# Channel vectors from ACT's queue, an early root table and an earlier first scaling, in a hybrid decoder layer

**Trace summary.** The page is one execution under the profiler, slowest core; times in us unless marked ns, Lnnn a source line. Parts: engine busy times, 40 slices in busy tenths (PEclk is TensorE's granted clock), DMA queues, the critical chain, the costliest instruction groups (busy, mean ns, idle before and its releaser), DMA issues.

```text
span 1547.6 us, 21067 instructions
## 1 busy us (share of the span) xinstructions
PE 1475.5 (95%) x6887; PEld 1016.1 (66%) x6887; DVE 1228.2 (79%) x1136; ACT 996.3 (64%) x796; POOL 378.9 (24%) x309
## 2 busy tenths in 40 slices
PE   5989989996999999999999999999999999999995
PEld 5866654454666666666766766666666766666662
DVE  4233454336899999999999999999999999999995
ACT  4234333232677777777777777777777777777773
POOL 3002222001222222223332222222223333222221
PEclk9999999996999999999999999999999999999997
DMA  8301002517899999999999999999999999999954
GB/s 297 105 6 46 10 1 108 198 48 279 312 371 367 376 375 361 373 375 371 367 352 377 361 387 369 372 376 364 367 372 363 377 368 367 360 387 362 388 195 143
DMA packets 92873, 454.73 MB, mean 294 GB/s; under 512 B 11358, under 2 KB 11728, under 8 KB 60080
## 3 DMA queue, kind: packets, MB, share of 16 engines
q1 hardware_dynamic: 84320, 432.37, 73.0%
q0 software_dynamic: 8528, 22.04, 6.4%
HBM read 438.93 MB, written 20.12 MB: 297 GB/s over the span
## 4 chain that ended last, share of the span: by engine, by line
PE 80%; DVE 2%; ACT 1%; DMA 1%; issue 0%; POOL 0%; POOLq 0%; ACTq 0%; DVEq 0%
PE bank L709 70%; PE bank L672 4%; PE bank L703 3%; PE bank L724 1%; PE bank L564 1%; PE bank L661 0%; DMA sum_rows<-misc,row_idx 0%; PE bank L697 0%; PE bank L651 0%; DVE ring L1431 0%; PE bank L621 0%; DVE res L1425 0%; DMA ring<-sum_rows 0%; ACT ring L1002 0%; DVE parts L1348 0%
## 5 line engine op out<-in xcount | busy, mean ns | idle before, releaser
L709 PE MATMUL bank<-parts 128*96 128x512 f32 x3072 | 993.1, 398 | 2.2 <-ACT misc L954 2.2
L1200 DVE TENSOR_TENSOR low<-ring,parts 128x2048 fp32r<-128x2048 f32 x384 | 870.4, 2288 | 73.7 <-ACT parts L908 73.7
L908 ACT ACTIVATE parts<-ring 128x2048 fp32r<-128x2048 f32 x384 | 738.7, 1924 | 276.1 <-PE bank L709 276.0
L709 PEld LDWEIGHTS bank<-parts 128*96 128x96 f32 x3072 | 498.7, 162 | 223.5 <-issue 15.8
L709 PE MATMUL bank<-low,parts 128*96 128x512 f32 x1536 | 608.7, 396 | 0.0
L709 PEld LDWEIGHTS bank<-low,parts 128*96 128x96 f32 x1536 | 249.2, 162 | 99.1
L1534 POOL DMA_INDIRECT misc<-ffn_rows,tok_idx x32 | 79.8, 2493 | 644.3 <-DVE tok_idx L1290 644.3
L553 PE MATMUL bank<-parts 128*128 128x512 f32 (+4 forms) x888 | 152.3, 331 | 6.6 <-DVE misc L1091 3.2
L553 PEld LDWEIGHTS bank<-parts 128*128 128x128 f32 (+1 forms) x888 | 129.8, 192 | 32.0 <-DVE parts L1046 9.5
L1557 POOL DMA_INDIRECT gate_rows_sb<-gate_rows,gate_idx x32 | 88.0, 2750 | 25.0 <-POOL gate_idx L1554 25.0
L1046 DVE TENSOR_TENSOR parts<-ring,parts 128x512 fp32r<-128x512 f32 x40 | 28.4, 709 | 67.6 <-ACT parts L812 67.6
(11 more groups left out here) (208 smaller groups left out, 874.9 us busy)
## 6 DMA issues: line engine op xcount, KB each, us to landing
ring<-in_w_gu_dram SPq DMA_DIRECT2D x256, 1024.0 KB, 7.4
ring<-in_w_down_dram SPq DMA_DIRECT2D x128, 1024.0 KB, 7.1
ring<-in_w_in_dram SPq DMA_DIRECT2D x6, 2048.0 KB, 9.2
ring<-in_w_out_dram SPq DMA_DIRECT2D x1, 4096.0 KB, 12.8
res<-in_x_dram SPq DMA_DIRECT2D x4, 512.0 KB, 5.2
sum_rows<-misc SPq DMA_DIRECT2D x4, 512.0 KB, 12.4
ffn_rows<-ring SPq DMA_DIRECT2D x4, 512.0 KB, 3.9
ring<-sum_rows SPq DMA_DIRECT2D x4, 512.0 KB, 4.9
```

Source lines behind the costliest of these rows:

```text
L709: mm = pe.matmul(out_bank[0:SLOTS, :], lhs[:, x_half, k, :], w[:, q * 512:(q + 1) * 512], start=(start and n == 0), stop=(stop and n == 2))
L908: act.activation(stage[:, g % STAGES, :, :], src, ACT.Copy).then_inc(hi_done, step_of(it, g))
L1200: v.tensor_tensor(dst, src, stage[:, g % STAGES, :, :].bitcast(F32), ALU.subtract).then_inc(lo_done, step_of(it, g))
```

**Starting point.**

| | before |
|---|---|
| time, median of 3 runs | 1550.62 us (1549.6 to 1553.49) |
| profiled execution: its time, its span | 1549.3 us, 1547.6 us |
| TensorE busy | 1475.5 us (95%) |
| VectorE busy | 1228.2 us (79%) |
| ScalarE busy | 996.3 us (64%) |
| GpSimd busy | 378.9 us (24%) |
| chain that ended last: TensorE's share | 80% |
| of that the experts' matmuls (L709) | 70% |

**Task.**

```python
def rms_norm(x, g):
    xf = x.astype(jnp.float32)
    y = xf * lax.rsqrt(jnp.mean(xf * xf, axis=-1, keepdims=True) + RMS_EPS)
    return (y * g.astype(jnp.float32)).astype(x.dtype)

def reference(x, meta_tokens, g_mix, w_in, ...):
    meta = jnp.broadcast_to(meta_tokens[None].astype(x.dtype), (b, N_META, x.shape[-1]))
    h = jnp.concatenate([meta, x], axis=1)          # 16 + 512 rows of 1024
    ...
        n = rms_norm(h, g_mix[l])
        proj = n @ w_in[l]                          # 1024 x 3072
        q, k, v, cb, cc, cx = jnp.split(proj, cuts, axis=-1)
        ...                                         # attention, convolution, output projection
        h = h + moe(rms_norm(h, g_ffn[l]), ...)     # 32 experts, top 4
    return rms_norm(h, g_final)[:, N_META:]
```

**Modification.** The five loads of channel vectors are issued by ACT, ahead of its first wait, and no longer by SyncE (SP), where they stood between the tiles of x and the weights of the projection. ACT then takes a root of the small constant into a column of `rs` that nothing reads, ahead of the meta rows' squares. On VectorE the scaling of the first tile of x now stands ahead of the copy of the channel vectors, and the loop no longer does it.

```diff
@@ sync
             for i in range(NT):
                 sp_.dma_start(res[:, i, :], x[0, i * P:(i + 1) * P, :]).then_inc(x_in[i], 16)
 
-            for src, at_, n in ((g_mix[0], G_MIX, 8), (g_attn_out[0], G_ATT, 4), (g_conv_out[0], G_CONV, 4), (conv_b[0], CONV_B, 4)):
-                sp_.dma_start(vec_rows[at_:at_ + n, :], src.rearrange("(a b) -> a b", b=P)).then_inc(vec_in, 16)
-            sp_.dma_start(vec_rows[CONV_W:CONV_W + 12, :], conv_w[0].rearrange("t (a b) -> (t a) b", b=P)).then_inc(vec_in, 16)
             for n, kind in enumerate(LOADS):
@@ scalar
+            for src, at_, n in ((g_mix[0], G_MIX, 8), (g_attn_out[0], G_ATT, 4), (g_conv_out[0], G_CONV, 4), (conv_b[0], CONV_B, 4)):
+                act.dma_start(vec_rows[at_:at_ + n, :], src.rearrange("(a b) -> a b", b=P)).then_inc(vec_in, 16)
+            act.dma_start(vec_rows[CONV_W:CONV_W + 12, :], conv_w[0].rearrange("t (a b) -> (t a) b", b=P)).then_inc(vec_in, 16)
             act.wait_ge(eps_ready, 1)
+            act.activation(rs[:, NT + 1:NT + 2], eps_t[:, :], ACT.Sqrt)
             for n in range(NT + 1):
                 act.wait_ge(x_in[NT if n == 0 else n - 1], 16)
@@ vector
             scale_rows(0)
+            scale_rows(1)
             v.wait_ge(vec_turned, 1)
             v.tensor_copy(vecT[:, :], banks[4][:, 0:32]).then_inc(vec_ready, 1)
             v.wait_ge(vec_ready, 1)
             for n in range(NT + 1):
-                if n < NT:
+                if 1 <= n < NT:
                     scale_rows(n + 1)
                 gain_rows(n)
```

**After the run.** The kernel needs nearly the same time, 0.35% less.

| | before | after |
|---|---|---|
| median of 20 executions each | 1550.51 us (1546.82 to 1554.46) | 1545.38 us (1539.17 to 1553.08) |
| ratio, 95% interval | | 0.9965 (0.995 to 0.9979) |
| profiled execution, its span | 1549.3 us, 1547.6 us | 1542.97 us, 1541.1 us |

The kernel is faster by 5.1 us at the median. By the interval that is 3.3 to 7.8 us.

What follows compares the result with a forecast made beforehand. The prediction took the first 27 us to be bound by a chain waiting for the last channel vector, not by TensorE's throughput. It subtracted 2.7 us: 1550.6 - 2.7 = 1547.9 us, range 1545.2 to 1551.0.

Steps and rivals of the forecast that it cites:

- 2.7 us for the opening: First 27 us: vectors leave beside x, their copy ends 3.1 us earlier, near 8.4 us; 2.7 us of that is subtracted.
- nothing for all that lies behind it: Behind the opening: the shift survives; the experts' stage, 1110 us with PE busy 1109.39 us, simply begins earlier.
- well before 7 us: Opening: five issues of about 0.3 us on ACT end near 2.6 us, and the vectors land well before 7 us.
- a place in the chain: Opening: one table load and a dummy root end about 4.2 us; first tile's root near 7.2 instead of 8.45 us.
- The loss of 0.4 us: Where the first weight group lands or GpSimd stretches a VectorE scaling (1.71 instead of 0.76 us): a little is lost.
- a changed clock cost time: 110 us ahead of the experts, clock at 0.85: losing 0.05 costs some 6 us, 1554 us; slower was given 0.06.

**Why the prediction was half right.**

The main cause is the landing of the channel vectors. Loaded by SyncE behind the four tiles of x, the last of them was issued at 4.58 us and their transpose ran at 10.95 us; loaded from the queue of ScalarE (ACT) it was issued at 2.47 us and the transpose ran at 7.84 us. Everything behind it in the opening moved by the same 3.1 us, and that lead reached the long run of matmuls (26.45 to 23.36 us) and the first scores of the attention (101.18 to 98.10 us) whole. With only the loads moved, the kernel ran at 0.9967 of the time before (0.9948 to 0.9987), about the 0.9965 of the whole change; with only the early root and the new order it ran at 0.9994 (0.9973 to 1.0015); with the whole change and the copy of the vectors held back to its old place it ran at 1.0007 (0.9992 to 1.0022).

The prediction had two terms: 2.7 us for the opening, and nothing for all that lies behind it. The first was nearly right, with the right mechanism; the second failed.

**The opening: the mechanism right.** The prediction had the copy of the vectors end near 8.4 us and the first gains start near 11.4 us, 3.1 us earlier. The trace has 8.35 and 11.44 us. Two details missed: the vectors didn't land "well before 7 us" but were turned at 7.84 us, just before the first tile's scaling ended (8.02 us), so the landing still sets the copy in this trace; in a second one the transpose ran at 7.61 us and the copy came right behind the scaling. And the early root and the new order, to which it gave a place in the chain, bring 0.3 us from copy to gains once the vectors are early (3.59 us without them, 3.28 us with them), and nothing with the vectors late (3.28 us either way). The first tile's scaled rows were hardly waited for: with only the loads moved TensorE, busy with the meta rows until then, waited 0.26 us for them.

Of the 3.1 us, 2.1 is the earlier issue (4.58 to 2.47 us); the other 1.0 is a shorter time from the end of the issue to the transpose, 6.1 us before and 5.05 us after. The Trainium skill, "DMA: Bandwidth & Descriptors", section "Issuing engines are not separate DMA queues", has it that transfers from all issuing engines run on the same 16 DMA engines and that a second issuer saves only issue time. The trace agrees with that for two thirds of the gain. Where the rest comes from is open. That the vectors no longer stand behind x in one queue does not explain it by itself: with the early root and the new order alone they did stand there, and took 4.8 us. Issuing the vectors from SyncE ahead of x wasn't tried.

**The loss of 0.4 us: not there.** The prediction took 2.7 us instead of 3.1, "a little being lost" at the first weights or at a VectorE scaling that GpSimd stretches. Nothing was lost. From the first gains to the long run of matmuls it took 11.90 us before and 11.92 after; that scaling, 1.71 us before, was 1.72 us after and came 3.1 us earlier.

**The step that failed: nothing for what lies behind the opening.** The prediction let a changed clock cost time, in the stage ahead of the experts; otherwise it held all behind the opening to be the same, and it gave 0.78 to a time within 0.3% of the one before. The medians then differed by 5.1 us, at a ratio of 0.9965: 2.4 us more than the 2.7 forecast. That 1545.4 us still lies just inside the stated range of 1545.2 to 1551.0 us is luck. Of the 2.4 us, 0.4 is the loss that wasn't there, and 2.0 us lie behind the opening. What can make such a difference shows in one profile of each kernel, 6.5 us apart, 3.4 of them behind the opening: the same 24 matmuls of the projection took 4.51 us before, in 8 us at a granted clock of 0.79, and 3.10 us at full clock after; eight transposes took 1.97 us at 1.2 GHz and 1.09 us at 2.4 GHz. These two make 2.3 of the 3.4 us.

Such stretches come and go without the change. A second profile of the kernel after spanned 1549.2 us, longer than a second one of the kernel before (1548.1 us), with an opening 3.6 us shorter: its attention ran at a clock of 0.95 and lasted 181.2 us, against 0.99 and 175.7 us. And the kernel before and the changed kernel with its copy held back, which open alike, have spans of 1548.1 and 1548.2 us where every stretch behind the opening is of one length and clock. A repeated measurement of the change gave 0.9974 (0.9956 to 0.9993), 2.7 us at the medians, which holds the 0.9980 that 3.1 us would be. That the medians of the first one differed by 2 us more may so be the luck of its executions; this is argued, not shown.

The Trainium skill, "TensorE: Matmul & The Clock Gate", section "Part 1: The HAM clock gate", says that the gate's observation runs freely and doesn't begin anew with a kernel, so that the same kernel is cold for more or fewer matmuls from run to run. The profiles agree: of the first 396 matmuls, the same in each kernel, the busy time was 72.0, 74.1 and 74.5 us.

What stays open: whether the shift also changes, on average, how often a lower clock falls on busy matmuls. The first interval, 0.995 to 0.9979, excludes 0.9980 by a hair; those of the second measurement and of the loads moved alone hold it, but all three ratios lie below it. Executions at one mean clock don't decide it: they differ between the kernels by 2 to 3 us at 0.985 and 0.977, and by 3 to 9 us at 0.979. Nor do the mean clocks on record explain the 2 us (the first 20 executions of the kernel before have none): over all others, the mean was 0.979 for the first 20 of the kernel after, 0.9775 for 12 more, and 0.978 to 0.979 for the kernel before.

**What to carry to other kernels.**

Small loads that the first operation of a chain needs should be issued early, here from the queue of an engine that is idle at the start: 16 KB issued behind 2 MB cost 3.1 us, and the chain passed that gain on to the first scores of the attention (3.08 us). Before counting a reordering, ask what the engine it feeds is doing then: scaling a tile earlier was worth 0.3 us at most while TensorE was still busy with the tile before. And where executions of one kernel spread by 0.9%, measure again and compare profiles whose stretches have the same length and granted clock before giving two microseconds a cause.

**What the runs showed that had not been expected.**

One kernel's executions spread by more than the change is worth, and the slower ones mostly at a lower granted clock: the kernel after ran from 1539.17 us (mean clock 0.983) to 1553.08 us (0.976). Between its two profiles, 1541.1 and 1549.2 us, the attention makes 5.1 of the 8.1 us. Over both kernels it lasted 175.7, 176.1, 178.7 and 181.2 us at 0.99, 0.98, 0.97 and 0.95, though the work is the same. The start is a second place. Of the run of 396 matmuls, the first 34 took 6.79 us with the vectors alone moved, where the kernel after did 54 in about that time:

```profile
23.42 6.79 PE L550 MATMUL bank<-parts 128*128 128x264 f32 x34 [0.55 <-DVE parts L1036]
```

```profile
23.36 6.83 PE L550 MATMUL bank<-parts 128*128 128x264 f32 x54 [0.55 <-DVE parts L1037]
```

(TensorE's timelines of the two, cut at 30 us.) The openings of the two differ by 0.06 us, and the attention's first scores by 2.45 us (100.55 and 98.10 us).
